# Experts two by two: another order of TensorE's work in a mixture-of-experts stage

## What was changed

Experts 2 to 27 are taken in pairs. For a pair the steps are now: first products of both, two scatters, the down products of the pair ahead, transposes of both. Experts 0, 1 and 28 to 31 stay single, with another order at the first ones: the tokens of expert 1 are copied ahead of the first product of expert 0, and the transposes of expert 0 come after the first half of expert 1's first product. The computation is the same.

```diff
+        self.add("tokens_of", l=l, e=1)
         for e in range(NE):
+            if 2 <= e < NE - 4:
+                if e % 2 == 0:
+                    self.pair(l, e, scp, o, xr)
+                continue
...
-            u = self.bank("act")
             for c in range(2):
-                i = self.take(...)
-                self.add("expert", l=l, e=e, c=c, i=i, u=u)
-                self.release(i)
-            if e + 1 < NE:
-                self.add("tokens_of", l=l, e=e + 1)
+                self.first_product(l, e, c)
+                if e == 1 and c == 0:
+                    self.turned_h(l, 0)
+            for x in {1: (2, 3), NE - 3: (NE - 2,), NE - 2: (NE - 1,)}.get(e, ()):
+                self.add("tokens_of", l=l, e=x)
+            if e == NE - 4:
+                for x in (e - 4, e - 3):
+                    self.add("scatter", l=l, e=x, scp=scp)
+                self.down(l, e - 2)
+                self.land(l, e - 2, o)
+            if e:
+                self.down(l, e - 1)
             if e == 1:
                 self.add("slot_rows", l=l, u=self.bank("dve"), tg=tg)
                 self.add("slot_weights", l=l, u=self.bank("dve"))
-            if e:
-                self.down(l, e - 1)
...
-            self.add("turn_h", l=l, e=e, u=self.bank("dve"))
-            if e == 0:
-                self.add("kept", l=l)
-            if e and e % 2 == 0:
-                for x in range(max(e - 3, 0), e - 1):
-                    self.add("scatter", l=l, e=x, scp=scp)
+            if e:
+                self.turned_h(l, e)
+            for x in {NE - 3: (NE - 6,), NE - 2: (NE - 5, NE - 4)}.get(e, ()):
+                self.add("scatter", l=l, e=x, scp=scp)
             if e:
                 self.land(l, e - 1, o)
...
+    def turned_h(self, l, e):
+        self.add("turn_h", l=l, e=e, u=self.bank("dve"))
+        if e == 0:
+            self.add("kept", l=l)
...
+    def pair(self, l, e, scp, o, xr):
+        for x in (e, e + 1):
+            for c in range(2):
+                self.first_product(l, x, c)
+            self.add("tokens_of", l=l, e=x + 2)
+        for x in range(max(e - 4, 0), e - 2):
+            self.add("scatter", l=l, e=x, scp=scp)
+        for x in range(max(e - 2, 1), e):
+            self.down(l, x)
+            self.land(l, x, o)
...
+        for x in (e, e + 1):
+            self.add("turn_h", l=l, e=x, u=self.bank("dve"))
...
```

More of the change, by code:

```diff
@@ L507, in first_layer @@
                 self.recall("H", "V0", "SC", "A0", "A1", "YA", "YB")
-            u = self.bank("act")
             for c in range(2):
-                i = self.take(*((name, (l, e // EPG, e % EPG), k, 1, 0, DE) for k in range(4 * c, 4 * c + 4)
-                                for name in ("w_exp_gate", "w_exp_up")))
-                self.add("expert", l=l, e=e, c=c, i=i, u=u)
-                self.release(i)
-            if e + 1 < NE:
-                self.add("tokens_of", l=l, e=e + 1)
+                self.first_product(l, e, c)
[10 more added lines that the diff above has]
+                self.down(l, e - 1)
             if e == 1:
@@ L518, in first_layer @@
                 self.add("slot_weights", l=l, u=self.bank("dve"))
-            if e:
-                self.down(l, e - 1)
             if e == NE - 1 and l == DEPTH - 1:
                 self.add("columns")
-            if e == 2:
-                self.pace = 0
-                self.spare.extend(("embedded", dict(l=l, t=t, c=c)) for t in range(T) for c in range(2))
             if e == 0:
@@ L561, in first_layer, with first_product @@
             self.add("spread", name="ln2", l=l, scp=self.use("scp", "dve"))
+    def turned_h(self, l, e):
+        self.add("turn_h", l=l, e=e, u=self.bank("dve"))
+        if e == 0:
+            self.add("kept", l=l)
+    def first_product(self, l, e, c):
+        i = self.take(*((name, (l, e // EPG, e % EPG), k, 1, 0, DE) for k in range(4 * c, 4 * c + 4)
+                        for name in ("w_exp_gate", "w_exp_up")))
+        if c == 0:
+            self.product_bank = self.bank("act")
+        self.add("expert", l=l, e=e, c=c, i=i, u=self.product_bank)
+        self.release(i)
+    def pair(self, l, e, scp, o, xr):
[8 more added lines that the diff above has]
+            self.land(l, x, o)
+        if e == 2:
+            self.pace = 0
+            self.spare.extend(("embedded", dict(l=l, t=t, c=c)) for t in range(T) for c in range(2))
+        for x in (e, e + 1):
+            self.add("turn_h", l=l, e=x, u=self.bank("dve"))
+        if e in (16, 18):
+            self.add("halved", l=l, t=e // 2 - 8, fa=xr)
+        if e == 20:
+            self.add("residual", l=l, fa=xr)
+        self.spread_out(2)
     def land(self, l, e, o):
```

## The program it belongs to

```python
def hierarchical_moe(x, w_rg, b_rg, w_re, b_re, w_g, w_u, w_d):
    ...                                   # 4 groups of 8 experts; one group, two experts for each token
    for g in range(N_GROUPS):
        hg = jax.nn.silu(jnp.einsum('nd,edf->nef', xt, w_g[g])) * jnp.einsum('nd,edf->nef', xt, w_u[g])
        y = y + jnp.einsum('nef,efd->nd', hg * comb[:, g, :, None].astype(hg.dtype), w_d[g])
```

## The kernel as it stood

| what | value |
|---|---|
| median of three runs | 1828.91 us (1826.46 to 1829.12) |
| profiled execution, its own time | 1828.19 us |
| its span in the trace | 1826.2 us |
| TensorE matmuls busy | 1781.6 us, 98% of the span |
| VectorE busy | 1125.4 us, 62% |
| ScalarE busy | 858.3 us, 47% |
| rate of transfers over the span | 233 GB/s |

### Its profile

How to read it: one execution, slowest core, us unless ns; L and a number is a source line. 1 busy time by engine, 2 the same in 40 slices (tenths; PEclk the granted TensorE clock), 3 DMA queues, 4 the chain that set the end, 5 groups by cost and what they waited for, 6 DMA issues and landing times.

```text
span 1826.2 us, 28717 instructions
## 1 busy us (share of the span) xinstructions
PE 1781.6 (98%) x11788; PEld 1446.8 (79%) x11788; DVE 1125.4 (62%) x2069; ACT 858.3 (47%) x1507; POOL 67.2 (4%) x77
## 2 busy tenths in 40 slices
PE   9999999999899999999989999999999999999998
PEld 8889875555688999555548899988888899988887
DVE  6986763333678767433248676775557577675555
ACT  5554532232455545323225655455555555455554
POOL 2000000000000000000001000001001000000001
PEclk9999999999999999999999999999999999999999
DMA  8437579999653475999994434445554633455552
GB/s 303 159 113 288 187 264 416 421 421 421 240 193 116 187 301 190 375 420 421 420 359 164 172 116 145 179 164 194 196 185 156 210 132 127 158 185 185 184 193 84
DMA packets 61082, 426.65 MB, mean 234 GB/s; under 512 B 6976, under 2 KB 7120, under 8 KB 11920
## 3 DMA queue, kind: packets, MB, share of 16 engines
q1 hardware_dynamic: 59760, 421.65, 60.9%
q0 software_dynamic: 464, 1.89, 0.3%
q10 hardware_dynamic: 720, 1.19, 0.2%
HBM read 423.66 MB, written 1.05 MB: 233 GB/s over the span
## 4 chain that ended last, share of the span: by engine, by line
PE 78%; DVE 15%; ACT 5%; issue 1%; POOL 1%; DMA 0%; DVEq 0%; POOLq 0%; ACTq 0%
PE bank L1164 60%; PE scp L1164 14%; DVE WSl L1574 6%; ACT SC L2258 2%; PE bank L1440 1%; DVE sm L1732 1%; ACT WSh L2200 1%; DVE scp L1730 1%; PE bank L1262 1%; PE bank L1288 1%; POOL sm L2464 1%; DVE XB L1838 1%; PE bank L1320 1%; DVE sm L1523 0%; DVE TMP L1717 0%
## 5 line engine op out<-in xcount | busy, mean ns | idle before, releaser
L1574 DVE TENSOR_TENSOR WSl<-ring,WSh 128x1024 fp32r<-128x1024 f32 (+4 forms) x404 | 460.3, 1183 | 149.1 <-ACT WSh L2200 148.8
L2200 ACT CAST WSh<-ring 128x1024 fp32r<-128x1024 f32 (+4 forms) x404 | 390.1, 1021 | 159.9 <-PE scp L1164 80.1
L1164 PE MATMUL bank<-XB,WSh 128*128 128x256 f32 (+1 forms) x1920 | 433.3, 314 | 0.8 <-DVE A L1773 0.8
L1164 PE MATMUL bank<-XB,WSl 128*128 128x256 f32 x1216 | 331.8, 281 | 0.0
L1164 PEld LDWEIGHTS bank<-XB,WSh 128*128 128x128 f32 x1920 | 311.1, 191 | 20.3 <-issue 1.9
L1164 PE MATMUL bank<-WSh,XB 128*128 128x512 f32 (+4 forms) x1088 | 313.9, 369 | 5.3 <-DVE WSl L1574 3.6
L1164 PEld LDWEIGHTS bank<-XB,WSl 128*128 128x128 f32 x1216 | 231.5, 190 | 6.5 <-DVE XB L1838 0.6
L1164 PEld LDWEIGHTS bank<-WSh,XB 128*128 128x128 f32 x1088 | 200.3, 190 | 35.5 <-DVE WSl L1574 4.4
L1164 PE MATMUL bank<-WSl,XB 128*128 128x512 f32 (+4 forms) x544 | 199.3, 366 | 0.0
L2070 DVE SCALAR_TENSOR_TENSOR TMP<-TMP,bank 128x128 f32<-128x128 f32 x64 | 18.4, 288 | 279.0 <-ACT TMP L2391 279.0
L1164 PE MATMUL scp<-WSh,FA 128*128 128x512 f32 x512 | 159.2, 389 | 0.0
(11 more groups left out here) (316 smaller groups left out, 2424.0 us busy)
## 6 DMA issues: line engine op xcount, KB each, us to landing
ring<-wts SPq DMA_DIRECT2D x222, 1024.0 KB, 4.8
A<-wts SPq DMA_DIRECT2D x64, 1024.0 KB, 14.3
V<-wts SPq DMA_DIRECT2D x30, 1024.0 KB, 15.6
WSF<-wts SPq DMA_DIRECT2D x24, 1024.0 KB, 16.1
SC<-wts SPq DMA_DIRECT2D x16, 1024.0 KB, 15.6
PT<-wts SPq DMA_DIRECT2D x14, 1024.0 KB, 16.6
H<-wts SPq DMA_DIRECT2D x12, 1024.0 KB, 16.1
ring<-wts SPq DMA_DIRECT2D x8, 584.0 KB, 5.4
```

Of the source, the lines that this page charges most:

```text
L1164: return nc.tensor.matmul(dst, lhsT, rhs, start=start, stop=stop)
L1574: nc.vector.tensor_tensor(lo[:, c], buf[:, c], hi[:, c].bitcast(F32), ALU.subtract).then_inc(*lo_done.inc(("block", i)))
L2200: nc.scalar.copy(hi[:, c], buffers[s.buffer][:, c]).then_inc(*hi_done.inc(("half", i, k)))
```

## Expected

TensorE's sequencer order was taken as the limit. 5.2 us from the pairs and about 1 us from the start, of which `kept` may take half, led to a forecast of 1823.8 us, range 1818.5 to 1829.5.

## Timing with the edit

Change in run time: +0.18%.

| what | before | after |
|---|---|---|
| median of 22 runs each, side by side | 1826.72 us | 1830.42 us |
| ratio after to before, 95% interval | | 1.0018 [1.0013, 1.0024] |
| profiled execution, its own time | 1828.19 us | 1829.69 us |
| its span | 1826.2 us | 1827.7 us |
| matmuls busy | 1781.6 us | 1780.7 us |

The kernel became slower, by 0.18%, 3.7 us between the medians. The profiled pair differs by only 1.5 us. That is likely because the trace of before has two falls of the clock outside the experts that the trace of after doesn't have (told at the end).

A forecast was written before the change was run, and what follows sets the result against it.

The forecast's parts named there:

- no new wait: On ScalarE and VectorE: the new order leaves several us of first product before any landed or transposed row is needed.
- the nearest case: Nearest to a new wait: the first down product's bank, needed again some 2.3 us later and emptied in about 1.7.
- The later `kept`: At the first expert, before `slot_rows`: may take back half of the about 1 us gained from two short waits.
- The saving in the steady pairs: TensorE, 13 pairs in each of two layers: 0.16 to 0.27 us a pair, say 0.2, giving 5.2 us.
- one change of kind less: Between TensorE's groups of matmuls, such as down to transpose: a pair has five changes and will have four.
- The short waits at the start: At the first expert, for its tokens and its evicted product: two waits go, worth about 1 us over both layers.
- the lead: Transfers' buffers: shrinks through the stage to some 5 us at the end, just enough; a block lands 15.6 us after issue.
- The way to the other side: Last pairs: lead runs out, down product's bank comes free late, 0.3 us a pair, 1832 us; slower had chance 0.12.

## Looking back

### Why the prediction was wrong

The forecast was 1823.8 us, 5.1 us under the 1828.91 us that was known of the kernel before, and 2.9 under the 1826.72 of its 22 later runs. Its own terms, 5.2 us from the pairs and 0.5 from the start, come to 5.7. The kernel took 1830.4 us and was slower by 3.7.

**The main cause.** `slot_rows` and `slot_weights` are two small steps, made once a layer, and every expert's landing needs their results. The new order at experts 0 and 1 puts the first down product ahead of them in the plan, and with it changes the turn in which the four PSUM banks are given out. The first product of expert 2 then needs the bank of that down product, and VectorE empties it last. TensorE waits 2.55 us in each layer, 5.1 us in all, and then runs the product at 1.2 GHz for most of its length, 5.16 and 6.34 us where it took 3.51, which is 4.5 us more. With the banks of the first down product and of `slot_rows` exchanged, and every step of the change left in its place, wait and slow stretch were gone and the kernel took 1822.1 us, 5.4 us less than before, while the change as made took 3.7 us more by its medians.

**The step that failed: no new wait.** The prediction said that VectorE and ScalarE had several us of first product before any landed row was needed, and put no new wait in its sum. As the nearest case it named the bank of the first down product, needed again some 2.3 us later and emptied in about 1.7. In a steady pair that holds: the trace shows that bank emptied 1.7 us after the down product and needed after 2.4. At the start it doesn't. There the down product ran from 262.86 to 264.68 us, the first product of expert 2 could have followed 2.2 us later, as it did with the banks exchanged, and the bank came free at about 269.4, after 4.7. Landing an expert needs the slot weights, and VectorE copied these at 266.77 us and did the transposed rows of expert 1 and a one-hot matrix before it landed expert 0. The later `kept`, which the prediction did price, was not the cause: it was done at 265.6, `slot_rows` and `slot_weights` followed the down product on TensorE without a gap, and VectorE waited 0.27 us for the former.

**The clock wasn't in the sum.** The prediction had no term for the clock. A wait in this kernel costs more than its length if the clock falls behind it. Here 5.1 us of wait cost 8.6 us in the kernel with the new start and no pairs (1833.3 us against 1824.7 with the banks exchanged) and about 9 us in the whole change. The Trainium skill, "TensorE: Matmul & The Clock Gate", section "Part 1: The HAM clock gate", has two levels of clock, 1.2 and 2.4 GHz, set by how busy TensorE has been. The traces agree: granted clock 0.67 and 0.54 over the two slow products, 1.00 over the same product without the wait.

**The saving in the steady pairs: there, but taken too large.** The forecast took 0.2 us a pair for one change of kind less between groups of matmuls, 5.2 us over 26 pairs. A pair went from 13.41 to 13.27 us, 0.14, so 3.6 us; with pairs alone, and experts 0 and 1 in the order of before, the kernel took 1825.0 us, 2.5 less than before (interval 0.5 to 3.8). The Trainium skill, "TensorEngine Tiling (Array Packing)", section "Key Properties", says that a change of tiling mode drains TensorE. The trace agrees that such changes cost time: two groups of transposes, each between matmuls of other shapes, took 0.36 us each, and four transposes together 0.59. That the time is a drain, no row here shows.

**The short waits at the start: taken too small.** The forecast gave 1 us over both layers for two short waits and let `kept` take half of it back. The trace of before has them at 0.47 and 0.48 us in each layer, 1.9 in all, and `kept` took nothing back. The new start without the bank wait gains 12.80 - 11.53 = 1.27 us in the first layer and 1.24 in the second, from expert 0 to expert 2, and alone took the kernel 2.8 us under before.

**The transfers: the lead was shorter than said, and it bounds the gain.** The forecast reckoned with some 5 us from a block's landing to its use at the end of the stage, from 15.6 us between issue and landing, which is a median over the whole kernel. Late in the stage the blocks of before took 22 to 27 us. From a block's landing to the first matmul that reads it, the shortest time in the trace of before is 2.0 us in the first layer and 2.6 in the second, and 1.5 and 0.9 in after, so neither waited. With the pairs alone it is 0.3 us in the first layer, and in the second TensorE waited twice for a block, 0.33 and 0.41 us, and gained 1.00 us in that layer for 2.16 in the first.

**The way to the other side that was named was a wait for a bank, in the wrong place.** It was put in the last pairs, from transfers that come late, at 0.3 us a pair; the wait lay at the first pair, from the slot weights, at 2.55 us once a layer. Its 1832 us came near the measured 1830.4 by luck.

### What to carry to other kernels

When banks or buffers are given out in turn, moving a step also moves who inherits whose buffer: after a change of order, name for each of the first steps the buffer's last user and when it is emptied, above all at the start and end of a loop, where the rhythm differs from the steady state. Here the steady gain of 0.14 us a pair was real, and one inherited bank undid it and more; the mend is to hand out the numbers in another order than the steps. Where TensorE is the limit, price a wait with the slow matmuls behind it, read from a row at the lower clock. The lead of transfers is read from landings and first uses at the place where it is shortest, not from a median over the kernel.

### What the runs showed that I had not expected

A wait of 2.55 us, after matmuls of 32 and 128 columns, was followed each time by a stretch at 1.2 GHz: in both layers of after, and in both of the kernel with the new start alone (granted clock 0.67 and 0.71 over the product there). The same small matmuls without the wait were followed by full clock in both layers of the two kernels with the banks exchanged.

Another fall comes and goes with nothing changed. Just behind the ranks of the router, where TensorE has some small matmuls and a wait of 0.47 us, the timeline of before has 128x352 matmuls at 1.2 GHz and that of after hasn't. The first two lines are of before, 0.79 us for two such matmuls and then 0.48; the fence below is the same step of after.

```profile
245.88 0.79 PE L1164 MATMUL bank<-WSh,XB 128*128 128x352 f32 x2
...
247.59 0.48 PE L1164 MATMUL bank<-WSh,XB 128*128 128x352 f32 x2
```

```profile
245.44 0.48 PE L1197 MATMUL bank<-WSh,XB 128*128 128x352 f32 x2
```

It costs 249.66 - 242.88 = 6.78 us from the router's last small matmuls to the gather, for 247.97 - 242.77 = 5.20 in after, so about 1.6 us a time. Of the six kernels' traces two have it in both layers, two in one and two in none, though this part of the code is the same in all. That is likely a part of the 4 us by which runs of one kernel differ (1825.0 to 1829.3 for before), and of why a single profiled pair shows 1.5 us where the medians show 3.7.
